# Neighbourhood attention: where VectorE copies a finished bank inside a step

## What was changed

In each step VectorE now copies out the finished bank of a job before it adds the bias and takes the maximum of that step, and after it has scaled the probabilities. Nothing else is edited.

```diff
             for n in range(NA_STEPS + 1):
                 if 0 <= n - 2 < N:
                     dve_na_prob(dve, n - 2)
+                for jb in jobs_done(n):
+                    dve_job(dve, jb)
                 if 0 <= n - 1 < N:
                     dve_na_max(dve, n - 1)
-                for jb in jobs_done(n):
-                    dve_job(dve, jb)
                 if 0 <= n - 2 < N:
                     dve_na_flip(dve, n - 2)
```

## The computation

```python
(q_na, k_na, v_na, q_hg, z_f, z_b, i_hg, g_hg, gate_na, gate_hg) = split_cols_2(a @ w_in[l])
y_na = neighbourhood_attention(hd(q_na), hd(k_na), hd(v_na), na_rpb[l]).reshape(B, L, NA_WIDTH) @ w_na_out[l]
y_hg = hgrn2_branch(q_hg, z_f, z_b, i_hg, g_hg, lb_all[:, l], hg_norm[l]) @ w_hg_out[l]
...
# inside neighbourhood_attention
s_win = jnp.where(in_win[:, None, :], s_win + bias[None], -1e30)
s = jnp.concatenate([s_win.reshape(B, H, rows, GRID_W, kh * GRID_W), s_meta], axis=-1)
p = jax.nn.softmax(s, axis=-1).astype(v.dtype)
o_grid = einsum(p_win, v_blk) + einsum(p_meta, vm)
```

## Where the time went without the edit

| what | value |
|---|---|
| time, median of 3 | 2178.8 us (2175.61 to 2184.22) |
| the profiled execution's own time | 2177.89 us |
| its span in the trace | 2175.7 us |
| mean granted clock of TensorE | 0.993 |
| busy, share of the span | PE 97%, PEld 77%, DVE 62%, ACT 42%, POOL 10% |
| the attention steps with the jobs, from the span's start | about 1390 to 1535 us |
| PE busy in 1390 to 1535 | 137.7 of 145 us (DVE 83.2, ACT 57.6) |
| the seven copies of L2502 | 670 to 682 ns each, from 1401.7 to 1530.8 us |
| their starts | 1401.68, 1417.45, 1447.23, 1472.50, 1491.92, 1517.23, 1530.85 us |

### One profiled run, no edit

One profiled execution on the slowest core, in us unless ns is written; L12 is line 12 of the kernel. 1 busy time (PEld: TensorE's weight loads), 2 busy tenths in 40 slices (PEclk: granted clock), 3 DMA queues, 4 the chain that ended last, 5 costly groups with the idle time before them and its releaser, 6 DMA issues.

```text
span 2175.7 us, 27098 instructions
## 1 busy us (share of the span) xinstructions
PE 2110.3 (97%) x10767; PEld 1671.1 (77%) x10771; DVE 1356.9 (62%) x2004; ACT 920.5 (42%) x1494; POOL 220.0 (10%) x212
## 2 busy tenths in 40 slices
PE   7999999999999999899999999999999999999998
PEld 6766568888887767688888888666878768888887
DVE  4888746867834367757687554356645435778753
ACT  3235545454443244445445442234423324544542
POOL 2210000000000011100000002020345320000000
PEclk9999999999999999999999999999999999999999
DMA  6420113223232321123333323131121213233231
GB/s 182 122 59 20 21 40 108 83 100 123 85 103 81 97 59 39 39 88 112 101 97 109 105 78 114 58 92 40 58 59 40 91 64 107 97 116 97 97 99 76
DMA packets 163511, 182.64 MB, mean 84 GB/s; under 512 B 19701, under 2 KB 123562, under 8 KB 163386
## 3 DMA queue, kind: packets, MB, share of 16 engines
q1 hardware_dynamic: 160736, 174.00, 25.5%
q0 software_dynamic: 2320, 6.80, 1.2%
q10 hardware_dynamic: 330, 0.12, 0.0%
HBM read 177.75 MB, written 2.17 MB: 83 GB/s over the span
## 4 chain that ended last, share of the span: by engine, by line
PE 85%; DVE 10%; ACT 2%; issue 2%; DMA 1%; SPq 0%; POOL 0%; POOLq 0%; ACTq 0%; DVEq 0%
PE banks L459 71%; PE banks L2849 3%; DVE wl L394 2%; ACT wh L390 1%; PE banks L2968 1%; PE banks L1568 1%; DVE big L1252 1%; PE banks L1604 1%; DVE uTl L642 1%; PE banks L1488 1%; DVE sm L1515 1%; DVE big L1558 1%; DVE m L1250 1%; PE banks L2108 1%; PE banks L2046 1%
## 5 line engine op out<-in xcount | busy, mean ns | idle before, releaser
L459 PE MATMUL banks<-uTh,wh 128*128 128x512 f32 (+1 forms) x1408 | 551.9, 392 | 11.3 <-ACT p L1981 3.6
L459 PE MATMUL banks<-uTh,wl 128*128 128x512 f32 (+1 forms) x1408 | 537.7, 382 | 0.0
L459 PE MATMUL banks<-uTl,wh 128*128 128x512 f32 (+1 forms) x1408 | 537.4, 382 | 0.0
L459 PE MATMUL banks<-wh,hTr 128*128 128x512 f32 x1552 | 488.2, 392 | 0.3 <-DVE hTr L2168 0.3
L394 DVE TENSOR_TENSOR wl<-stg,wh 128x2048 fp32r<-128x2048 f32 x133 | 307.3, 2311 | 224.5 <-ACT wh L390 223.8
L459 PEld LDWEIGHTS banks<-wh,hTr 128*128 128x128 f32 x1552 | 291.9, 188 | 64.3 <-DVE wl L394 2.4
L390 ACT ACTIVATE wh<-stg 128x2048 fp32r<-128x2048 f32 x133 | 252.9, 1902 | 194.5 <-PE banks L459 175.4
L459 PEld LDWEIGHTS banks<-uTh,wh 128*128 128x128 f32 x1408 | 267.1, 190 | 65.6 <-issue 9.5
L459 PEld LDWEIGHTS banks<-uTh,wl 128*128 128x128 f32 x1408 | 266.8, 189 | 51.5
L459 PEld LDWEIGHTS banks<-uTl,wh 128*128 128x128 f32 x1408 | 267.4, 190 | 49.7 <-issue 2.4
L459 PE MATMUL banks<-wl,hTr 128*128 128x512 f32 x776 | 302.7, 390 | 0.0
(11 more groups left out here) (383 smaller groups left out, 2789.8 us busy)
## 6 DMA issues: line engine op xcount, KB each, us to landing
stg<-mlp_w_up SPq DMA_DIRECT2D x32, 1024.0 KB, 5.3
stg<-mlp_w_down SPq DMA_DIRECT2D x26, 1024.0 KB, 5.3
stg<-w_in SPq DMA_DIRECT2D x20, 1024.0 KB, 5.3
stg<-w_up SPq DMA_DIRECT2D x16, 1024.0 KB, 5.3
stg<-w_down SPq DMA_DIRECT2D x13, 1024.0 KB, 5.2
stg<-odd_w_in SPq DMA_DIRECT2D x16, 512.0 KB, 4.7
big<-mlp_w_down SPq DMA_DIRECT2D x6, 1024.0 KB, 7.5
big<-even_cmp_w SPq DMA_DIRECT2D x4, 1024.0 KB, 5.6
```

The lines of the kernel that those rows point to most:

```text
L459: t = pe.matmul(outp, x, y, start=(start and k == 0 and m == 0), stop=(stop and k == n - 1 and m == 2))
```

## A guess before measuring

The prediction took TensorE to bound the stage, with VectorE's order worth only TensorE's waits. One wait of 1.6 us off 2178.8 and all else at zero gave 2177.2 us, range 2173 to 2182.5.

## Timing with the edit

Run time stayed within half a per cent, down by 0.28%.

The changed kernel took 2173.03 us (median of 13, 2171.86 to 2174.99) against 2178.97 us (median of 13, 2175.61 to 2184.36) for the kernel before: ratio 0.9972, 95% interval 0.9965 to 0.998. Measured again later on one chip it took 2175.57 us (11 executions) against 2179.15 us (29): ratio 0.9981, interval 0.9971 to 0.9992. So it is faster by 5.9 us in one measurement and 3.6 us in the other; forecast were 1.6 us. Both profiled executions lie 1.1 to 1.2 us under the medians of their thirteen, so the pair, 6.0 us apart in span, is typical of the first measurement.

A forecast was written before the change was run, and what follows sets the result against it.

The forecast's parts named there:

- TensorE sets the pace: Between 1390 and 1535 us TensorE is busy 137.7 of 145 us, VectorE 83; VectorE's order is worth only TensorE's waits.
- the wait of 1.64 us: TensorE's idle time before job 2 at 1402.42 us; the first copy, ending at about 1399.9, would remove it.
- the six other copies bring nothing: The later copies in the stage already free their banks ahead of use, so moving them gains 0 us.
- two waits trade: Fifth step: TensorE's score-bank signal wait grows from 0.20 to about 0.9 us, its 0.76 us meta wait shrinks equally; sum zero.
- the way to a slower kernel: Later maximum passed on through exp and turned probabilities at five copies: 3.4 us against 1.6 gained, about 2180.6 us; slower 0.03.
- The sum: Whole kernel: 2178.8 - 1.6 = 2177.2 us, 0.07% less, under the 0.4% spread of the earlier times.
- the whole term: The forecast's only gain, 1.6 us, from TensorE's wait for the first copy.

## Review

### Why the prediction had the right wait and too small a sum

**The cause of the measured gain.** The kernel is 5.9 us faster in one measurement and 3.6 us in another (2178.97 to 2173.03 and 2179.15 to 2175.57 us). 1.96 us of it, by the traces, is one wait of TensorE that went: the matmuls of job 2, which need the bank of job 0, had to wait until VectorE copied it out, behind two additions and a maximum. That it is the first copy that works is shown: with it alone moved the kernel took 2175.27 us beside 2177.17 for the unedited kernel, and in a later measurement 2175.58 beside 2175.57 for the whole change; with the six others alone 2177.51 beside 2177.17 for the unedited kernel; with the first copy given to ScalarE and VectorE's order of work else as before 2175.74. The wait shows at equal clock too: executions of the kernels without it took 2174.55 us at a clock of 0.995, 2175.64 at 0.994 and 2177.96 at 0.993 in the mean (19, 19 and 8 of them), those with it 2175.56, 2177.87 and 2179.51 (10, 28 and 26), so 1.0, 2.2 and 1.6 us more (the clock is known to 0.001 only). The rest goes with TensorE's granted clock. Executions of the kernel before differ by 1.9 us for each 0.001 of mean clock, and the changed kernel's mean clock was 0.9951 in the first measurement and 0.9942 in the second, against 0.9934 and 0.9935 in the sets of the kernel before that have a clock by execution (25 and 29). That is an estimate of 0.0017 x 1.9 / 0.001 = 3.2 us and 0.0007 x 1.9 / 0.001 = 1.3 us; with the wait 5.2 of 5.9 and 3.3 of 3.6 us. Why the clock is higher on average without the wait is open. In the profiled pair 2.81 us of the difference lie ahead of the first instruction that the change moves, in code that is the same, and the kernel with the first copy on ScalarE, which has the wait gone, still had a slow stretch there. A part is luck, the draw of executions: two sets of the unedited kernel in one measurement differ by 1.9 us in the median and by 0.0006 in mean clock, almost the 0.0007 of the second measurement.

**That TensorE sets the pace, and only its waits for VectorE count:** right. From the weight split ahead of the first copy to the one behind it the changed kernel is 1.99 us shorter, and from there to about 1535 us, over the six other copies, 0.03 us longer (104.58 against 104.55). All gain in the stage is one wait of TensorE.

**That the first copy, made at about 1399.9 us, takes away the wait of 1.64 us:** the mechanism is right. In the changed kernel the copy ends 0.8 us before TensorE asks for the bank, and no wait is left. The size was a little short. The 1.64 us are the idle time between a matmul's modelled end and the next start; the stage got 1.96 us shorter. From start to start the gap was 2.03 us where 0.23 is the pace, so 1.80 us, and the first matmuls after it were 0.16 us slower than matmuls in a stream.

**That the six other copies bring nothing:** right as far as the times tell, by the run that moved those alone (ratio 0.9993, interval 0.9984 to 1.0002, that is up to 3.5 us faster or 0.4 slower, and 0.3 us slower than the unedited kernel beside it) and by the equal times of first copy alone and whole change. The traces show one thing that was overlooked: these copies hold back the signal on which GpSimd starts its bias additions by 0.6 us. With the first copy alone in front one of the additions began just ahead of a scaling on VectorE in both profiled executions, which cost 2.64 us there (77.97 us from split to split against 75.33); in the six other profiled executions, of all other orders, it began behind it.

**That the additions, now 0.68 us later, cost nothing in the fifth step because two waits trade:** right to 0.1 us. The waits were 0.20 and 0.76 us and became 0.80 and 0.16.

**That the way to a slower kernel, late maxima passed on at five copies, would give 2180.6 us:** it did not happen. With all copies but the first moved the kernel took 2177.51 us beside 2177.17 for the unedited one.

**The sum, 2178.8 - 1.6 = 2177.2 us:** the step that failed. It took one wait from a median of three and put everything else at nothing, the clock included. The granted clock stood in the profile before as 0.993, and its cost was not read: stretches at 1.2 GHz, one of which (around 1360 us, with seven matmuls that start 0.43 us apart in place of 0.23) is worth 1.62 us, as much as the whole term. They come and go between executions of one code, so that 0.001 of mean clock is 1.9 us. The sum's one term measured 1.96 us in place of 1.6, and the term left out, the clock, is by the estimate above another 3.2 us in the first measurement and 1.3 in the second, partly luck. The time measured 2173.03 and 2175.57 us, of which the first lies at the very edge of the forecast range of 2173 to 2182.5.

### What to carry to other kernels

A copy that frees a bank goes in front of work that nobody needs at once, but it is worth only the wait that the matmul engine has for it: look in the list of its waits for the copy's line, and one of seven copies may be all. Count such a wait from start to start of the matmuls on either side, less their pace, and add the slower restart: here 1.96 us for 1.64 shown. Ask also what the work that is put off releases on other engines: here it was the start of GpSimd's additions, one of which can hold up VectorE. When the term in question is as small as one stretch at the lower clock (1.6 us here), compare the clock of the executions too and align the two traces at landmarks before and behind the change, or a large part of the answer may be the draw.

### What the runs showed of the hardware

- Stretches at the lower clock come and go in one code. Around 1360 us, behind 0.93 us of idle time, TensorE fell to a start every 0.43 us in the kernel before and not in the changed kernel, whose instructions are the same up to there (granted clock in 1350 to 1365: 0.89 and 1.00). Four of the eight profiled executions have it.
- A scaling on VectorE (128x528 f32 in SBUF, two of them, 0.90 us) took 2.51 us when a GpSimd addition (128x896 f32, 2.17 us) had begun 0.36 us before it, and 0.90 us when it began 0.56 us ahead of that addition, which then took 2.29 us. The Trainium skill, "SBUF — State Buffer", section "Who interferes with whom", says that VectorE's second port pair is shared with GpSimd under an exclusive lock; the trace agrees, as the scaling ends 0.70 us behind the addition, about when it would have ended had it done little before the addition was over (1459.14 + 2.17 = 1461.31 us, the scaling ends at 1462.01). Who comes first is decided by GpSimd's arrival, 29.3 and 29.4 us behind a weight split in the two executions with the long scaling and 30.1 to 30.6 in six without, while VectorE arrives 29.6 to 29.7 us behind it in all; it makes a difference of 2.64 us in that place.
- ScalarE's copy of a 128x512 f32 bank took 0.58 us (the one at 1397.32 us) and VectorE's 0.68.
